# Delta rule of the prompt: the triangular inverse on two 64x64 diagonal halves per head

## The edit

The first five levels act inside the two 64x64 diagonal blocks of a 128x128 matrix, and these are now stored one above the other in 64 columns (X, Yh, AT, atm, Wm). Each product becomes two products of 64x64x64 per head, one on partitions 0 to 63 and one on partitions 64 to 127. The sixth level adds only the block between the halves: two products of 64x64x64 per head, from a copy of that block (ATo). The fifth update writes Y in full width. The masks come in 64 columns from the host, the same for both halves. The core of the diff:

```diff
-        up = sb("up", [P, LEV, P])
-        lo = sb("lo", [P, 2, P])
-        dec, A, Wm, atm0, atm1 = (sb(n, [P, 2, C]) for n in ("dec", "A", "Wm", "atm0", "atm1"))
-        X, Y, AT, at, qg, kd, bv = (sb(n, [P, 2, 2, C]) for n in ("X", "Y", "AT", "at", "qg", "kd", "bv"))
+        masks = sb("masks", [P, 2 + LEV - 1, HALF])
+        lo = sb("lo", [P, P])
+        dec, A = (sb(n, [P, 2, C]) for n in ("dec", "A"))
+        Wm, atm0, atm1 = (sb(n, [P, 2, C // 2]) for n in ("Wm", "atm0", "atm1"))
+        X, Yh, AT = (sb(n, [P, 2, 2, C // 2]) for n in ("X", "Yh", "AT"))
+        ATo = sb("ATo", [HALF, 2, 2, C // 2])
+        Y, at, qg, kd, bv = (sb(n, [P, 2, 2, C]) for n in ("Y", "at", "qg", "kd", "bv"))
...
         hd = lambda h: slice(h * P, (h + 1) * P)
+        hh = lambda h: slice(h * HALF, (h + 1) * HALF)
         as4 = lambda t: t.rearrange("p (h x) -> p h x", h=H4)
+        halves = [slice(b * HALF, (b + 1) * HALF) for b in range(2)]
+        lower, upper = halves
+        ident, first_lower, masked = masks[:, 0, :], masks[:, 1, :], lambda l: masks[:, 2 + l, :]
         R = LEV - 1
+        RA = R - 1
...
             for p in range(NP):
                 e = p % 2
                 for l in range(1, LEV):
-                    n = p * R + l
+                    n, na = p * R + l, p * RA + l
                     for L in lanes:
                         pe.wait_ge(s[f"X0{L}"], p + 1)
-                        pe.wait_ge(s[f"atm{L}"], n)
                         if n > 1:
                             pe.wait_ge(s[f"XYs{L}"], n - 1)
-                        for h in range(H4):
-                            mm = pe.matmul(ps[:, 2 * L, hd(h)], atm[l % 2][:, L, hd(h)], X[:, e, L, hd(h)], start=True, stop=True)
+                        if l < R:
+                            pe.wait_ge(s[f"atm{L}"], na)
+                            for h in range(H4):
+                                for r in halves:
+                                    mm = pe.matmul(ps[r, 2 * L, hh(h)], atm[na % 2][r, L, hh(h)], X[r, e, L, hh(h)], start=True, stop=True)
+                        else:
+                            for h in range(H4):
+                                mm = pe.matmul(ps[upper, 2 * L, hh(h)], ATo[:, e, L, hh(h)], X[lower, e, L, hh(h)], start=True, stop=True)
                         mm.then_inc(s[f"Wm{L}"], 1)
                     for what, i in gap(p, 2 * l - 2):
                         piece(what, i)
                     for L in lanes:
                         pe.wait_ge(s[f"Wc{L}"], n)
-                        for h in range(H4):
-                            if l < LEV - 1:
-                                pe.matmul(ps[:, 2 * L, hd(h)], Y[:, e, L, hd(h)], Wm[:, L, hd(h)], start=True, stop=True)
-                            mm = pe.matmul(ps[:, 2 * L + 1, hd(h)], Wm[:, L, hd(h)], Y[:, e, L, hd(h)], start=True, stop=True)
+                        if l < R:
+                            for h in range(H4):
+                                for r in halves:
+                                    pe.matmul(ps[r, 2 * L, C // 2 + h * HALF:C // 2 + (h + 1) * HALF], Yh[r, e, L, hh(h)], Wm[r, L, hh(h)], start=True, stop=True)
+                            for h in range(H4):
+                                for r in halves:
+                                    mm = pe.matmul(ps[r, 2 * L + 1, hh(h)], Wm[r, L, hh(h)], Yh[r, e, L, hh(h)], start=True, stop=True)
+                        else:
+                            for h in range(H4):
+                                mm = pe.matmul(ps[lower, 2 * L + 1, hh(h)], Wm[upper, L, hh(h)], as4(Y[upper, e, L])[:, h, HALF:P], start=True, stop=True)
                         mm.then_inc(s[f"XY{L}"], 1)
                     for what, i in gap(p, 2 * l - 1):
...
                 if what == "turn":
                     act.wait_ge(s["turnedA"], i + 1)
-                    act.activation(AT[:, e, L], ps[:, ONE, :], ACT.Copy).then_inc(s["ATc"], 1)
+                    for b, r in enumerate(halves):
+                        act.activation(as4(AT[r, e, L]), as4(ps[r, ONE, :])[:, :, halves[b]], ACT.Copy)
+                    act.activation(as4(ATo[:, e, L]), as4(ps[lower, ONE, :])[:, :, upper], ACT.Copy).then_inc(s["ATc"], 1)
                     act.wait_ge(s["turnedQ"], i + 1)
...
                 for l in range(1, LEV):
                     for L in lanes:
                         act.wait_ge(s[f"Wm{L}"], p * R + l)
-                        act.activation(Wm[:, L], ps[:, 2 * L, :], ACT.Copy).then_inc(s[f"Wc{L}"], 1)
+                        r = slice(0, P) if l < R else upper
+                        act.activation(Wm[r, L], ps[r, 2 * L, 0:C // 2], ACT.Copy).then_inc(s[f"Wc{L}"], 1)
...
             for p in range(NP):
                 e = p % 2
-                for l in range(1, LEV):
-                    n = p * R + l
+                for l in range(1, R):
+                    na = p * RA + l
                     for L in lanes:
                         pool.wait_ge(s["ATc"], 2 * p + L + 1)
-                        if n >= 3:
-                            pool.wait_ge(s[f"Wm{L}"], n - 2)
-                        pool.tensor_tensor(as4(atm[l % 2][:, L]), as4(AT[:, e, L]), mid(up[:, l, :], H4), ALU.mult).then_inc(s[f"atm{L}"], 1)
-                    if l >= LEV - 2 and p + 1 < NP:
-                        values(2 * p + 2 + l - (LEV - 2))
+                        if na >= 3:
+
+                            pool.wait_ge(s[f"Wm{L}"], (na - 3) // RA * R + (na - 3) % RA + 1)
+                        pool.tensor_tensor(as4(atm[na % 2][:, L]), as4(AT[:, e, L]), mid(masked(l), H4), ALU.mult).then_inc(s[f"atm{L}"], 1)
+                    if l >= R - 2 and p + 1 < NP:
+                        values(2 * p + 2 + l - (R - 2))
...
                     dve.tensor_tensor(dec[:, L], ps[:, TWO, :], dec[:, L], ALU.mult).then_inc(s["qks"], 1)
-                    link(dve.tensor_tensor(as4(X[:, e, L]), as4(A[:, L]), mid(lo[:, 1, :], H4), ALU.mult))
-                    dve.tensor_tensor(as4(X[:, e, L]), mid(c.ident[:], H4), as4(X[:, e, L]), ALU.subtract)
+                    for b, r in enumerate(halves):
+                        y = dve.tensor_tensor(as4(X[r, e, L]), as4(A[r, L])[:, :, halves[b]], mid(first_lower[r], H4), ALU.mult)
+                    link(y)
+                    dve.tensor_tensor(as4(X[:, e, L]), mid(ident, H4), as4(X[:, e, L]), ALU.subtract)
                 if what == "turn":
                     dve.wait_ge(s["ATc"], i + 1)
-                    link(dve.tensor_tensor(as4(Y[:, e, L]), as4(AT[:, e, L]), mid(up[:, 0, :], H4), ALU.mult))
-                    dve.tensor_tensor(as4(Y[:, e, L]), mid(c.ident[:], H4), as4(Y[:, e, L]), ALU.subtract).then_inc(s[f"X0{L}"], 1)
+                    link(dve.tensor_tensor(as4(Yh[:, e, L]), as4(AT[:, e, L]), mid(masked(0), H4), ALU.mult))
+                    dve.tensor_tensor(as4(Yh[:, e, L]), mid(ident, H4), as4(Yh[:, e, L]), ALU.subtract).then_inc(s[f"X0{L}"], 1)
...
@@ -1540,9 +1569,16 @@
                     for L in lanes:
                         dve.wait_ge(s[f"X0{L}"], p + 1)
                         dve.wait_ge(s[f"XY{L}"], p * R + l)
-                        if l < LEV - 1:
-                            dve.tensor_tensor(X[:, e, L], X[:, e, L], ps[:, 2 * L, :], ALU.subtract)
-                        dve.tensor_tensor(Y[:, e, L], Y[:, e, L], ps[:, 2 * L + 1, :], ALU.subtract).then_inc(s[f"XYs{L}"], 1)
+                        if l < R:
+                            dve.tensor_tensor(X[:, e, L], X[:, e, L], ps[:, 2 * L, C // 2:C], ALU.subtract)
+                        if l < R - 1:
+                            y = dve.tensor_tensor(Yh[:, e, L], Yh[:, e, L], ps[:, 2 * L + 1, 0:C // 2], ALU.subtract)
+                        elif l < R:
+                            for b, r in enumerate(halves):
+                                y = dve.tensor_tensor(as4(Y[r, e, L])[:, :, halves[b]], as4(Yh[r, e, L]), as4(ps[r, 2 * L + 1, 0:C // 2]), ALU.subtract)
+                        else:
+                            y = dve.tensor_scalar(as4(Y[lower, e, L])[:, :, upper], as4(ps[lower, 2 * L + 1, 0:C // 2]), -1.0, None, ALU.mult)
+                        y.then_inc(s[f"XYs{L}"], 1)
                     for what, i in gap(p, 2 * l - 1):
```

More of the change, by code:

```diff
@@ L52 @@
 LEV = 7
+HALF = P // 2
 FINE = 5
@@ L1307, in _ @@
         def _(sp):
-            sp.dma_start(up[:], dr["up"]).then_inc(s["in"], 16)
-            sp.dma_start(lo[:], dr["lo"][:, 0:3:2, :]).then_inc(s["in"], 16)
+            sp.dma_start(masks[:], dr["halves"]).then_inc(s["in"], 16)
+            sp.dma_start(lo[:], dr["lo"]).then_inc(s["in"], 16)
             sp.wait_ge(s["Su"], NBLK)
@@ L1494, in piece @@
                     dve.wait_ge(s["dec"], i + 1)
-                    link(dve.tensor_tensor(as4(dec[:, L]), as4(dec[:, L]), mid(lo[:, 0, :], H4), ALU.mult))
+                    link(dve.tensor_tensor(as4(dec[:, L]), as4(dec[:, L]), mid(lo[:], H4), ALU.mult))
                     dve.wait_ge(s["kk"], i + 1)
@@ L1527, in _ @@
```

(10 more changed lines are left out.)

## What the kernel has to compute

```python
def step(S, xs):
    qc, kc, vc, bc, gc = xs
    G = jnp.cumsum(gc, -1)
    dec = jnp.where(incl, jnp.exp(jnp.where(incl, G[..., :, None] - G[..., None, :], 0.0)), 0.0)
    kb = kc * bc[..., None]
    A = jnp.where(strict, jnp.einsum('bhtk,bhsk->bhts', kb, kc) * dec, 0.0)
    Tm = lax.linalg.triangular_solve(eye + A, jnp.broadcast_to(eye, A.shape), left_side=True, lower=True)
    u = Tm @ (vc * bc[..., None])
    w = Tm @ (kb * jnp.exp(G)[..., None])
    v_new = u - w @ S
    attn = jnp.einsum('bhtk,bhsk->bhts', qc, kc) * dec
    o = (qc * jnp.exp(G)[..., None]) @ S + attn @ v_new
    S = S * jnp.exp(G[..., -1])[..., None, None] + jnp.einsum(
        'bhtk,bhtv->bhkv', kc * jnp.exp(G[..., -1:] - G)[..., None], v_new)
    return S, o
```

## Baseline

| what | value |
|---|---|
| time, median of 3 runs | 2878.43 us |
| profiled execution, span | 2877.2 us |
| TensorE busy over the span | 2508.0 us (87%) |
| VectorE busy over the span | 1268.6 us (44%) |
| first and last copy of Wm start | 881.2 us, 1077.4 us |
| update of X on VectorE, 128x512 from PSUM | 686 ns each, x40 |
| copy of Wm on ScalarE, 128x512 | 594 ns each, x48 |
| mask of atm on GpSimd, 128x512 | 1496 ns each, x48 |

### One profiled run, no edit

How to read it: one execution, slowest core, us unless ns; L and a number is a source line. 1 busy time by engine, 2 the same in 40 slices (tenths; PEclk the granted TensorE clock), 3 DMA queues, 4 the chain that set the end, 5 groups by cost and what they waited for, 6 DMA issues and landing times. The chain is left out here.

```text
span 2877.2 us, 41619 instructions
## 1 busy us (share of the span) xinstructions
PE 2508.0 (87%) x16243; PEld 2032.3 (71%) x16243; DVE 1268.6 (44%) x2180; ACT 1035.4 (36%) x1429; POOL 698.0 (24%) x529
## 2 busy tenths in 40 slices
PE   8989699969978996789768999998996978999991
PEld 7966456659958994778747888887444747777770
DVE  1042366645527664544431111011444128888876
ACT  1100276753232324454511111110011236777763
POOL 2231144433224333534301111110003410011102
PEclk9989689989988998999856999999995989999995
DMA  4353800021100003100031111111112039999977
GB/s 135 82 176 95 186 21 1 2 91 44 44 11 1 1 1 147 43 31 23 31 153 48 41 37 43 44 44 57 64 74 90 1 119 367 392 392 384 388 305 264
DMA packets 88472, 321.78 MB, mean 112 GB/s; under 512 B 14893, under 2 KB 36157, under 8 KB 68405
## 3 DMA queue, kind: packets, MB, share of 16 engines
q1 hardware_dynamic: 66982, 266.20, 26.0%
q10 hardware_dynamic: 12752, 28.14, 2.9%
q0 software_dynamic: 8608, 25.65, 2.5%
HBM read 281.40 MB, written 42.74 MB: 113 GB/s over the span
## 5 line engine op out<-in xcount | busy, mean ns | idle before, releaser
L2738 DVE TENSOR_TENSOR ex_low<-ex_raw,ex_high 128x2048 fp32r<-128x2048 f32 x138 | 309.0, 2286 | 27.1 <-ACT ex_high L2734 26.4
L2734 ACT ACTIVATE ex_high<-ex_raw 128x2048 fp32r<-128x2048 f32 x138 | 256.2, 1910 | 23.4 <-ACT o L2928 15.3
L172 PE MATMUL ps<-hx_high,mg_wg 128*128 128x344 f32 x576 | 191.5, 332 | 6.9 <-POOL mg_wg L2260 6.9
L174 PE MATMUL ps<-hx_low,mg_wg 128*128 128x344 f32 x576 | 185.1, 321 | 0.0
L173 PE MATMUL ps<-hx_high,mg_wg 128*128 128x344 f32 x576 | 184.8, 321 | 0.0
L1035 POOL TENSOR_SCALAR np_z<-np_z,np_sm 128x640 f32<-128x640 f32 (+12 forms) x128 | 125.3, 1003 | 231.7 <-DVE np_sm L1001 231.7
L2278 PE MATMUL ps<-o,hx_wb 128*128 128x344 f32 x576 | 170.4, 452 | 0.0
L2260 POOL TENSOR_TENSOR mg_wg<-hx_raw,mg_wg 128x1024 fp32r<-128x1024 f32 x24 | 56.4, 2352 | 429.5 <-ACT mg_wg L2288 429.5
L2749 PE MATMUL ps<-ex_high,ex_xh 128*128 128x512 f32 x368 | 150.4, 409 | 8.3 <-DVE ex_xl L2972 8.3
L2751 PE MATMUL ps<-ex_low,ex_xh 128*128 128x512 f32 x368 | 147.3, 400 | 0.0
L2750 PE MATMUL ps<-ex_high,ex_xl 128*128 128x512 f32 x368 | 147.3, 400 | 0.0
(11 more groups left out here) (566 smaller groups left out, 6103.0 us busy)
## 6 DMA issues: line engine op xcount, KB each, us to landing
ex_raw<-in_w_eg SPq DMA_DIRECT2D x46, 1024.0 KB, 7.3
ex_raw<-in_w_eu SPq DMA_DIRECT2D x46, 1024.0 KB, 9.6
ex_raw<-in_w_ed SPq DMA_DIRECT2D x46, 1024.0 KB, 9.7
hx_raw<-in_w_mg SPq DMA_DIRECT2D x24, 512.0 KB, 4.0
scratch_s_rows<-o ACTq DMA_DIRECT2D x23, 512.0 KB, 9.0
dnp_w<-in_w_dn SPq DMA_DIRECT2D x16, 512.0 KB, 3.5
hg_raw<-in_w_hg SPq DMA_DIRECT2D x16, 512.0 KB, 3.6
ns_pg<-in_cache SPq DMA_DIRECT2D x32, 192.0 KB, 2.8
```

The lines of the kernel that those rows point to most:

```text
L172: pe.matmul(out, w[:, 0, k, :], x.high[:, k, tokens], start=first, stop=False)
L174: return pe.matmul(out, w[:, 0, k, :], x.low[:, k, tokens], start=False, stop=final)
L2734: act.activation(self.high[:, q], self.raw[:, q], ACT.Copy).then_inc(self.high_done[q], 1)
L2738: eng.tensor_tensor(self.low[:, q], self.raw[:, q], self.high[:, q], ALU.subtract).then_inc(self.low_done[q], 1)
```

## Timing with the edit

The edit saved 1.8% of the run time.

The changed kernel took 2825.49 us (median of 4 runs, 2822.27 to 2829.99) where the kernel before took 2878.17 us in the runs beside it: a ratio of 0.9821, 95% interval 0.9806 to 0.9836. In a second set it took 2823.52 against 2874.17 us, 0.9815 (0.9786 to 0.9844). 51 to 53 us are gained; 2832 us was predicted, with a range of 2818 to 2856.

A forecast was written before the change was run, and what follows sets the result against it. TensorE was taken to bound the delta rule stretch: products from 121 to 62 us, 59 us less, minus 13 us for waits, gives 46 us gained and 2832 us, 8 times in 10 between 2818 and 2856.

The forecast's parts named there:

- The term of the products: Delta rule's inverse products on TensorE: 121 us before, 62 us with the two halves side by side, 59 us less.
- 0.009 us for 32 columns: 32-column instructions on four parts in turn: about 0.009 us each, a quarter or less of their width's need in a row.
- its slow case: Delta rule stretch: clock falls to 0.50, 62 plus some 74 us of TensorE work take 272 us; about 2955 us.
- without overlap: Inverse products: if the halves don't overlap, the 1920 cost 109 us, only level six gains; about 2870 us.
- The term taken off: Delta rule pairs: some 3 us a pair for waits between product, copy and update hidden so far; 13 us off 59.
- the forecast of 46 us for the levels: Delta rule stretch: 59 us less on TensorE, less 13 us for waits, gives 46 us gained.
- The other engines: Delta rule: VectorE's updates, ScalarE's copies and GpSimd's masks halve too, which keeps them from becoming the whole limit.
- The clock, a risk: Delta rule stretch: shorter bursts leave gaps where the granted clock falls to 0.50; about 2955 us; slower had chance 0.05.

## Review

### Why the prediction was right

**Main cause, shown.** The inverse's products take TensorE half as long, because the products of the two 64x64 halves, issued in turn, run side by side on different parts of the array: 0.0282 us per instruction in turn against 0.0577 us on one part. The six levels of the four pairs, a stretch that TensorE bounded, shrank from 196.2 to 152.2 us (from the first to the last copy of Wm). With each product issued twice, so that TensorE's products took about what they took before (123 us by the same steps, before 121) and all else stayed as changed, the kernel took 2876.59 us, 1.0006 of the time before (0.9994 to 1.0019): without the saving on the products there is no gain, as the lighter work of the other engines and what the new form costs TensorE besides (below) then cancel out. With only the order turned round, one half's four heads and then the other's, an instruction took 0.0408 us and the kernel 16 us longer.

The Trainium skill, "TensorEngine Tiling (Array Packing)", section Key Properties, says that different tiles can load weights and multiply in parallel. The trace agrees: 0.0282 against 0.0577 us.

**The term of the products, right.** The prediction put them at 121 us before and 62 us after, from 0.111 us for 128 columns, 0.057 us for 64 columns on one part, and the overlap read off a stage with four parts in turn. Measured are 61.5 us. Three side sums of the prediction do not come out, and none of them enters its 2832 us: 0.009 us for 32 columns is about a third, not a quarter, of what their width would need at 0.057 us for 64; the 74 us of other pieces in its slow case hold the 14.5 us in which TensorE was idle; and without overlap its own numbers give 117 instead of 121 us, so about 2874 us and not 2870.

**The term taken off, right in size and wrong in cause.** The prediction took 13 us off for waits between product, copy and update that would come into the open. They did not: TensorE was idle for 14.5 us of the levels before and 15.0 us after, at the same clock. But the stretch shrank by 44.0 us where the products lost 59.5, so 15 us are missing. Some 14 of them lie where 64-wide and 128-wide work meet: over the 37 places where a group of 64-wide products stands between 128-wide pieces, the median step into the group is 0.31 us and the one out of it 0.20 us, where the kernel before has 0.11 us for both and a step inside the group takes 0.03 us. That is about 0.2 us in and a little under 0.2 us out, 14 us in all. The run with each product issued twice has the same 37 groups: 2 us more of products, 8.4 us less idle and 3 to 4 us less lost to the clock would have made it some 10 us faster over the levels than the kernel before, and it was 3.4 us slower, some 13 us that no other row explains. No run took the meetings away by itself. That the forecast of 46 us for the levels came within 2 us of the measured 44 is to this extent luck: the 13 us were set aside for another cause.

The Trainium skill, "TensorEngine Tiling (Array Packing)", section Key Properties, says that a change of the tiling mode drains TensorE, without a figure. The steps of 0.31 us in and 0.20 us out agree with that.

**The other engines, underrated.** The prediction had them keep up and gave them no share. That is half right. While TensorE is the limit they are worth some 12 us at most: with each product issued twice and the copies, updates and masks halved, TensorE waited 8.4 us less over the levels than before and lost 3 to 4 us less to the clock, but the meetings of 64-wide and 128-wide work took as much, and the time was that of before. With TensorE's work halved they carry half of the gain: with copies, updates and masks in 512 columns again the kernel took 2850.35 us, 26.8 us more than the changed one, and with VectorE's part alone 2841.87 us. Before the change most of VectorE's 131 us hid behind TensorE's 182. One place where the path leads through VectorE is the start of each later pair. TensorE waits there, by the trace, not for the new pair's values but for VectorE's last update of the old pair's Y, which stands in VectorE's fixed order behind the start of the new pair's Yh and a piece of 1.21 us. The third pair of the changed kernel (start, us in all, the wait before it in brackets; the first of the two updates at L1580 ends at 960.00 us):

```profile
957.72 0.83 DVE L1538 TENSOR_TENSOR dp_Yh<-dp_masks,dp_Yh 128x256 f32<-128x256 f32 x1
958.47 1.21 DVE L1540 TENSOR_TENSOR dp_kd<-dp_kd,dp_dcol 128x512 f32<-128x512 f32 x1
959.60 0.74 DVE L1580 TENSOR_SCALAR dp_Y<-ps 64x256 f32<-64x256 f32 x2
960.11 1.97 PE L1406 MATMUL ps<-dp_X,dp_atm 64*64 64x64 f32 x32 [2.56 <-issue]
```

The wait comes three times: 3.27 us each in the kernel before, 2.56 in the changed one, 4.18 with the other engines at 512 columns. By the code the waiting product reads nothing of that update; no run left the wait out.

**The clock, a risk that came in small.** The prediction's way to a slower kernel was a granted clock of 0.50 in the gaps between shorter bursts. It happens: in the profiled execution of the changed kernel the clock is at 0.50, the lower of the two levels, from about the end of the 2.56 us wait on at the starts of the second and the third pair, but not at the fourth; in its second trace it fell at or soon after the end of all three such waits, in the kernel before at two of the three. Where it does, 32 instructions take 1.81 us and not 1.01. The third pair in the kernel after, by the timeline of weight loads (start, us in all) and by stretch (busy time of TensorE, its loads, VectorE, ScalarE and GpSimd, granted clock, DMA):

```profile
956.40 1.00 PEld L1424 LDWEIGHTS ps<-dp_Y,dp_Wm 64*64 64x64 f32 x16 [0.16 <-issue]
960.08 1.81 PEld L1406 LDWEIGHTS ps<-dp_X,dp_atm 64*64 64x64 f32 x32 [2.67 <-issue]
```

```profile
950.00:960.00 10.00, 6.54 (x113) 5.83 (x112) 9.17 (x20) 2.97 (x7) 4.87 (x5) 0.95 0.01 2
960.00:965.00 5.00, 4.89 (x58) 4.58 (x60) 1.22 (x6) 0.77 (x2) 1.70 (x3) 0.50 0.00 0
```

Over the levels that is 0.96 against 0.97 before, as good as nothing. With copies, updates and masks in 512 columns again it was 0.90, and the same work kept TensorE busy 8.2 us longer, beside 14.2 us more of waits.

**What the prediction had not in it.** 44 us of the 51 to 53 lie in the levels, where 46 were forecast. The rest shows in the expert stage, whose code is unchanged: 419.6 and 420.3 us in the two traces of the changed kernel, 429.1 and 427.3 in those of the kernel before, with TensorE waiting 1.3 and 3.5 against 10.4 and 9.1 us for gathered rows. It does not simply belong to the new masks or tiles, as four variants of the changed kernel had 424 to 430 us there, with waits of 7.6 to 11.3 us. The DMA engines are busy nearly without a break in that stage (shares of 0.95 to 1.01 over seven windows of 50 us in both kernels), and moved 386 GB/s there on average in the first trace of the kernel before and 397 in that of the changed one. What sets the rate is open.

### What to carry to other kernels

Where TensorE bounds a stretch and matrices have blocks of zeros, cut the product into blocks that fall on different parts of the array and issue them in turn: the order matters, as in runs of eight on one part some two fifths of the overlap were lost here (0.0408 us per instruction, between 0.0282 and 0.0577). Count the places where block-wide and full-wide products meet, some 0.4 us each here, and keep them few. Halve the evacuation and the updates along with the products: here they carried half of the gain once TensorE's work was halved, and showed none on the whole while it was not. See in the trace which instruction ends a wait before putting it down to new values; and reckon a long wait of TensorE at more than its length, as the run with longer waits also had a lower granted clock.

### What was not expected of the hardware

- Eight instructions on one part and then eight on the other still overlap in part: 0.0408 us each, between 0.0282 in turn and 0.0577 on one part.
- A change between 128-wide and 64-wide products costs about 0.2 us each way: median steps of 0.31 us in and 0.20 us out over 37 groups, where a step is 0.11 us among 128-wide and 0.03 us among 64-wide products.
- Longer waits of TensorE cost more than their length: with copies, updates and masks in 512 columns again, 14.2 us more of idle time came with 8.2 us more of busy time for the same work, at a granted clock of 0.90 instead of 0.96. Not every long wait does it: one of 3.27 us in the kernel before and one of 2.56 us in the changed one were followed by the full clock.
